# Expert rounds of a two-block network: the stationary tiles begin 256 and 384 bytes off the place of the moving weights

## The diff under test

In front of `tokens_hl` 64 words (256 bytes) are left free, in front of `hidden_hl` 32 more. The two tensors thus begin 256 and 384 bytes further on. The limit in the assertion is raised by the gaps; nothing else is edited.

```
         HALF = SLOT // 2
         w_high, w_low = split_sb("w_high", 3, HALF), split_sb("w_low", 2, HALF)
+        TOKENS_GAP, HIDDEN_GAP = 64, 32
+        split_sb("tokens_gap", TOKENS_GAP)
         tokens_hl = split_sb("tokens_hl", 2, KT, P)
+        split_sb("hidden_gap", HIDDEN_GAP)
         hidden_hl = split_sb("hidden_hl", 2, F_EXPERT // P, P)
         h_split = h_high, h_low
-        assert 5 * HALF + 2 * (KT + F_EXPERT // P) * P <= HIGHS * PART + 2 * SLAB + XN
+        assert 5 * HALF + TOKENS_GAP + HIDDEN_GAP + 2 * (KT + F_EXPERT // P) * P <= HIGHS * PART + 2 * SLAB + XN
```

## The program it belongs to

```
logits = hn @ router_w + router_b            # 8 experts, two chosen for each token
for e in range(8):                           # D = 1024, expert width 3584
    out = out + gates[:, e:e+1] * ((silu(hn @ wg[e]) * (hn @ wu[e])) @ wd[e])
```

## The kernel as it stood

| | |
|---|---|
| runs | 2215.56, 2216.4, 2220.39 us; median 2216.4 |
| profiled execution: span | 2210.3 us (its own time is recorded by this span alone) |
| PE busy | 2130.1 us, 96% |
| PE weight loads (PEld) | 1807.9 us, 82% |
| DVE busy | 1730.5 us, 78% |
| ACT busy | 1345.5 us, 61% |
| DMA | 621.27 MB, mean 281 GB/s |
| granted TensorE clock, mean | 0.990 |

### One profiled run, no edit

How to read it: one execution, slowest core, us unless ns; L and a number is a source line. 1 busy time by engine, 2 the same in 40 slices (tenths; PEclk the granted TensorE clock), 3 DMA queues, 4 the chain that set the end, 5 groups by cost and what they waited for, 6 DMA issues and landing times.

```text
span 2210.3 us, 30651 instructions
## 1 busy us (share of the span) xinstructions
PE 2130.1 (96%) x11803; PEld 1807.9 (82%) x11803; DVE 1730.5 (78%) x1691; ACT 1345.5 (61%) x1445; POOL 106.9 (5%) x138
## 2 busy tenths in 40 slices
PE   7999999999999999999999999999999999999995
PEld 6877897789878695998897788888888888888884
DVE  7567667777764764677889888988988888988996
ACT  4754445565434423443684678777777777777874
POOL 2000000000010010101000000000000000000000
PEclk9999999999999999999999999999999999999998
DMA  8854654557876312777765899999999999999994
GB/s 316 290 191 170 222 191 157 181 200 258 299 247 247 134 67 77 272 253 287 246 224 187 296 380 373 393 365 391 363 390 375 383 366 388 378 378 390 368 388 164
DMA packets 249520, 621.27 MB, mean 281 GB/s; under 512 B 13722, under 2 KB 22293, under 8 KB 249366
## 3 DMA queue, kind: packets, MB, share of 16 engines
q1 hardware_dynamic: 229524, 530.29, 65.8%
q0 software_dynamic: 16864, 81.86, 10.4%
q10 hardware_dynamic: 3042, 7.87, 0.9%
HBM read 611.60 MB, written 12.58 MB: 282 GB/s over the span
## 4 chain that ended last, share of the span: by engine, by line
PE 82%; DVE 10%; ACT 3%; DMA 2%; issue 2%; ACTq 0%; POOL 0%; DVEq 0%; POOLq 0%
PE ps L1588 27%; PE ps L1593 14%; PE ps L723 13%; PE ps L769 9%; PE ps L750 6%; DVE ring_low L2359 2%; DVE ada L2368 2%; DVE arena L2368 2%; PE ps L825 2%; ACT arena L1634 1%; DVE arena L2359 1%; PE ps L1559 1%; PE ps L1377 1%; ACT part_high L1637 1%; DMA arena<-in_w_ada 1%
## 5 line engine op out<-in xcount | busy, mean ns | idle before, releaser
L3374 DVE TENSOR_TENSOR w_low<-ring,w_high 128x2048 fp32r<-128x2048 f32 x288 | 655.5, 2288 | 87.3 <-PE ps L1593 66.6
L2324 ACT CAST w_high<-ring 128x2048 fp32r<-128x2048 f32 x288 | 549.1, 1910 | 175.5 <-PE ps L1593 156.5
L1637 ACT CAST part_high<-ring 128x1024 fp32r<-128x1024 f32 x287 | 296.6, 1048 | 282.0 <-PE ps L769 115.0
L1588 PE MATMUL ps<-w_high,tokens_hl 128*128 128x512 f32 x1792 | 449.3, 393 | 2.0 <-ACT w_high L2324 2.0
L2359 DVE TENSOR_TENSOR ring_low<-ring,part_high 128x1024 fp32r<-128x1024 f32 x287 | 341.3, 1218 | 138.3 <-ACT part_high L1637 136.4
L1588 PEld LDWEIGHTS ps<-w_high,tokens_hl 128*128 128x128 f32 x1792 | 334.4, 188 | 70.5 <-ACT w_high L2324 2.2
L769 PE MATMUL ps<-part_high,arena_split 128*128 128x512 f32 x752 | 237.4, 396 | 6.2 <-issue 4.2
L1593 PE MATMUL ps<-w_low,tokens_hl 128*128 128x512 f32 x896 | 240.2, 390 | 0.1
L1588 PE MATMUL ps<-w_high,hidden_hl 128*128 128x512 f32 x896 | 224.0, 392 | 0.0
L1593 PEld LDWEIGHTS ps<-w_low,tokens_hl 128*128 128x128 f32 x896 | 168.3, 188 | 36.3 <-DVE w_low L3374 0.6
L1588 PEld LDWEIGHTS ps<-w_high,hidden_hl 128*128 128x128 f32 x896 | 166.4, 188 | 33.6
(11 more groups left out here) (303 smaller groups left out, 2427.4 us busy)
## 6 DMA issues: line engine op xcount, KB each, us to landing
ring<-in_moe_w_gate SPq DMA_DIRECT2D x96, 1024.0 KB, 7.7
ring<-in_moe_w_up SPq DMA_DIRECT2D x96, 1024.0 KB, 7.9
ring<-in_moe_w_down SPq DMA_DIRECT2D x96, 1024.0 KB, 7.0
slab<-in_ada_w POOLq DMA_DIRECT2D x64, 768.0 KB, 5.5
ring<-in_w_in SPq DMA_DIRECT2D x19, 2048.0 KB, 7.8
ring<-in_w_ff SPq DMA_DIRECT2D x16, 2048.0 KB, 8.7
hT<-in_moe_w_up SPq DMA_DIRECT2D x16, 1024.0 KB, 7.7
hT<-in_moe_w_gate SPq DMA_DIRECT2D x16, 1024.0 KB, 8.3
```

The source lines that it names most:

```text
L1588: pe.matmul(ps[:, bank, :], acts[:, x_, k0 + k, :], high[:, k, h * 512:(h + 1) * 512], start=(start and k + x_ == 0), stop=False)
L1637: L(nc.scalar.copy(o, i), s)
L2324: nc.scalar.copy(high, whole).then_inc(sem("high_ready"), 1)
L3374: V.tensor_tensor(low, whole, high.bitcast(F32), ALU.subtract).then_inc(sem("low_ready"), 1)
```

## Forecast, written ahead of the run

TensorE was taken to bound the kernel through 4032 expert matmuls, 226.7 ns apart. Terms 0 + 0 + 0 left the span at 2210.3 us; the median lies 6.1 above, so 2216 us, range 2186 to 2236 for 8 in 10.

## Measured

The kernel needs nearly the same time, 0.35% more.

The changed kernel takes 2222.98 us (median of 14 runs, 2221.75 to 2225.49), the kernel before 2215.51 (14 runs, 2211.14 to 2221.96). The ratio is 1.0035 with a 95% interval of 1.0027 to 1.0043: slower by 7.8 us (6.0 to 9.5). The forecast was 2216.0, no change.

What follows compares the result with a forecast made beforehand.

Steps and rivals of the forecast that it cites:

- What bounds the kernel: Expert rounds: TensorE always busy, nothing waits for weights; time is 4032 matmuls times their start-to-start, 226.7 ns.
- Writers and readers on the other engines: DVE, ScalarE, GpSimd: same shapes at other starts; 336 subtractions 14 ns off would be 4.7 us; taken as 0.
- The reads of TensorE: Expert matmuls: distances 256 (gate, up) and 384 (down) priced at 0; ends -43.5 and +19 us.
- surplus: Expert matmuls: 226.7 ns less line 825's 215.9 leaves 10.8 ns each, 43.5 us over 4032, all the change can be after.
- rows at 96 bytes: Feature products, line 723, 256 columns: eight matmuls take 0.96 us at distance 96, 0.95 at 0; off the place not faster.
- those of line 769: 512-column matmuls in ff2 and mix_out, distances 48, 96 and 144: 231.0 and 231.4 ns, no less than 226.7.
- upper end: Slow end of the range for TensorE's reads: all 4032 expert matmuls from 226.7 to 231.4 ns, +19 us.
- the even rhythm breaks: Slower rival, chance 0.19: expert steps need distance 0 to run evenly, else stay at 231 ns; +17 to +19 us, 2233 to 2235.
- likeliest: Whole kernel: no change, 2216 us, own range 2212 to 2220, chance 0.46.
- the two reads miss each other: Faster rival, chance 0.35: at 256 and 384 expert matmuls lose surplus, 8 to 43.5 us, in the middle 26, so 2190 us.
- step just after a transposition: Expert step with same addresses, durations 387 to 395 ns against an even 389; said a place shift could act like a time shift.
- The two read ports: Skill page on TensorE: moving data and weights read through independent ports, so no surplus to remove; its gap formula gives 215.8 ns.

Runs made afterwards that it cites:

- 160 and 96 in the table: Changed kernel with other gaps: tokens 96, activations 160 bytes off modulo 256; 2239.95 us, kernel before 2214.04.
- 16 and 32: Changed kernel with other gaps: tokens 16, activations 32 bytes off modulo 256; 2236.50 us, kernel before 2214.04.
- all four moved: Kernel before with a gap ahead of `w_high`, moving `w_high`, `w_low`, `tokens_hl` and `hidden_hl` by 128 bytes; 2213.88 us, kernel before 2216.37.
- swapped: Changed kernel with other gaps: tokens 384, activations 768 bytes off (256 modulo 512); 2226.97 us, kernel before 2214.2.

## Afterwards

### Why the prediction was wrong

**What bounds the kernel: right.** In all kernels the time follows the start-to-start of the expert matmuls: PE is busy for all of the 750 us from 1400 to 2150, and DVE, ScalarE and DMA (380 to 369 GB/s) slow down with it.

**Writers and readers on the other engines, taken at 0: right.** The subtraction (now line 3377) takes 2287 ns in the mean:

```profile
L3377 DVE TENSOR_TENSOR w_low<-ring,w_high 128x2048 fp32r<-128x2048 f32 x288 | 655.3, 2287 | 91.1 <-PE ps L1596 71.2
```

That is inside the 2281 to 2295 of the earlier trace rows; its idle time before, waiting for PE, shows that it has room. With both tensors moved by 256 bytes the time is that of before (2215.82 against 2216.37 us), so the moved writers cost nothing that shows.

**The reads of TensorE, "from the nearest rows I take 0 for distances 256 and 384": right for 256, wrong for 384.** This is the step that failed. It set one price for both, and the measured ones are 0 for 2688 matmuls and, in the even run of the down steps, +5.7 ns for 1344. That 256 came out right was luck: the reason given, that the surplus "goes with the weight load beside the matmul, not with the place", was wrong, and 256 happens to be a distance that is as good as 0. The prediction took as nearest the rows at 96 bytes, which cost no less and hardly more (0.96 against 0.95 us for eight); but those matmuls have 256 columns, and with 512 the expert rounds pay 6.7 to 7.7 ns for 96 bytes to either side (160 and 96 in the table). The nearer rows were those of line 769: 512 columns, off the multiple of 512, 231.0 and 231.4 ns. Beside the 226.7 of the expert rounds they spoke for a price that depends on the place, and they were used only as the upper end. For that they were too low: at other distances the expert rounds pay up to 234.4. And the 231.0 is the price of a mixture, like that of `w_low` alone at 128: in ff2 two of three matmuls read `part_high`, at distance 0, and only the third, with `ring_low`, stands 96 off.

**The rival "the even rhythm breaks": right in its sign and for the down steps of this change, wrong in its extent.** It got 0.19; by its share the wide range, up to 2236, takes in the 2222.98, which the likeliest's own, 2212 to 2220, does not. What was held against it, that the new distances are multiples of 128 like all the present ones, fell: the present ones are multiples of 512, and the experiments put the dividing number at 256. Its price, 231 in all steps, +17 to +19 us, was for the wrong set: it came true in the down steps alone, at 232.4, hence 7 to 8 us. "Tokens and hidden have different distances, so they may part" was written beside the other rival, and they did part. Its signs were as forecast, 229 to 232 a matmul and spread durations, a little beyond the upper end. Its mechanism holds only in part: at 16 and 32 the rhythm is even, and slower all the same.

**The rival "the two reads miss each other", 0.35: fell.** The step just after a transposition, with some durations at 387 ns, was its evidence; none of the 14 distances that the runs put into the expert rounds gives a start-to-start under 226.7 in the mean of a step, which is also that of the kernel before. The surplus of 10.8 ns over line 825 stays, and what it consists of is open.

**The two read ports.** By the Trainium skill, "TensorE: Matmul & The Clock Gate", section "Step-by-step: what each phase is for", moving data and weights come through two independent ports, and the next load takes no read bandwidth from the running matmul. From that one would expect no effect of the distance between the two places. Here the same instructions take 226.7 to 234.4 ns by that distance alone, so the measurement decides against this expectation for float32r matmuls of 512 columns. The formula that the prediction takes from the section "Back-to-back issue gap" of the same page is given there for an isolated matmul, and not for a stream with a weight load beside each; its 215.8 ns is no test of these rounds.

**What is shown, and what is open.** Shown: the distance between moving slice and stationary tile sets the price (experiments with all four moved, and swapped), its period fits 256 (0, 256, 512 and 768 are alike, and so are 128 and 384), and the loss of the change comes from the 384 alone. Only argued: that the load of the next tile meets the running matmul's reads; no run shows where they would meet. Not tried in the expert rounds: 48, 80, 112 and 144 bytes, and 176, 192 and 208 in the other kind of step, so that the odd 208 between 192 and 224 could belong to the gate steps rather than to the distance.

### What to carry to other kernels

In rounds like these, 512-column float32r matmuls each with its own weight load, keep the stationary tiles at a multiple of 256 bytes from the moving slices, or up to 32 below; one tensor of odd length ahead of them cost 2 to 8 ns on each matmul here. Other forms were not tried: at 256 columns the one pair of rows that there is shows hardly a difference. When a price has to be taken from the nearest rows, "nearest" is first of all the same shape of instruction, and a state that only one stage of the kernel has (here every pair 0 modulo 512, and the shortest start-to-start) is a reason to give a loss from leaving it a larger chance. Two operands that are moved by different amounts are two changes: each gets its own price and its own chance.

### What was not expected of the hardware

The prices stand at a few levels: 226.7, 228.9, 232 to 234.4 ns. The step from the lowest to 233.3 is 6.67 ns, which is 16 cycles at 2.4 GHz; what they are is not shown. The good place is one-sided: 4, 16 and 32 bytes below a multiple of 256 cost nothing, 8 bytes above cost 6.7 ns. And the disturbance is not kept to the matmul with the bad distance: four of twelve slow the other eight as well.
